# First two units behind both inner norms run on rows that are not yet divided by the root; the panels leave the gaps

**Trace summary.** How to read it: one execution, slowest core, us unless ns; L and a number is a source line. 1 busy time by engine, 2 the same in 40 slices (tenths; PEclk the granted TensorE clock), 3 DMA queues, 4 the chain that set the end, 5 groups by cost and what they waited for, 6 DMA issues and landing times. The chain is left out here.

```text
span 1317.4 us, 22659 instructions
## 1 busy us (share of the span) xinstructions
PE 1261.7 (96%) x9096; PEld 1155.2 (88%) x9096; DVE 769.7 (58%) x1326; ACT 619.2 (47%) x1070; POOL 206.7 (16%) x377
## 2 busy tenths in 40 slices
PE   6899999998999899999999999999989999999997
PEld 3799999997997777778998889888989979999997
DVE  1644445446885466675388786865566565555433
ACT  3433334334657555655356665554652343333342
POOL 4100000001550321220023222312400010000010
PEclk9899999999999999999999999999999989999998
DMA  9867778676433679985574366365335554454451
GB/s 304 241 191 243 229 235 247 197 216 204 129 97 128 216 262 328 331 267 147 171 204 129 115 182 199 109 197 161 107 101 174 173 180 147 154 160 120 144 152 41
DMA packets 258862, 241.56 MB, mean 183 GB/s; under 512 B 8607, under 2 KB 242479, under 8 KB 258710
## 3 DMA queue, kind: packets, MB, share of 16 engines
q1 hardware_dynamic: 249262, 211.03, 52.6%
q0 software_dynamic: 9024, 28.91, 6.6%
q10 hardware_dynamic: 472, 0.17, 0.1%
HBM read 209.88 MB, written 30.21 MB: 182 GB/s over the span
## 5 line engine op out<-in xcount | busy, mean ns | idle before, releaser
L2164 DVE TENSOR_TENSOR w_lo<-ring,w_hi 128x1024 fp32r<-128x1024 f32 (+1 forms) x264 | 336.6, 1276 | 409.4 <-ACT w_hi L1585 408.6
L1585 ACT ACTIVATE w_hi<-ring 128x1024 fp32r<-128x1024 f32 (+1 forms) x264 | 289.4, 1097 | 500.7 <-PE bank L863 493.5
L863 PE MATMUL bank<-u_hi,w_hi 128*128 128x320 f32 x1536 | 272.1, 320 | 10.2 <-ACT u_hi L1610 5.1
L863 PEld LDWEIGHTS bank<-u_hi,w_hi 128*128 128x128 f32 x1536 | 236.9, 191 | 26.0 <-issue 16.6
L863 PE MATMUL bank<-u_lo,w_hi 128*128 128x320 f32 x1536 | 257.9, 311 | 0.0
L863 PE MATMUL bank<-u_hi,w_lo 128*128 128x320 f32 x1536 | 257.0, 310 | 0.2
L863 PEld LDWEIGHTS bank<-u_lo,w_hi 128*128 128x128 f32 x1536 | 235.2, 189 | 0.0
L863 PEld LDWEIGHTS bank<-u_hi,w_lo 128*128 128x128 f32 x1536 | 233.7, 188 | 0.8 <-DVE w_lo L2164 0.7
L659 POOL TENSOR_TENSOR arena<-arena 128x320 f32<-128x320 f32 x24 | 20.9, 872 | 609.7 <-ACT arena L1597 597.2
L860 PE MATMUL aux<-ident,arena 128*128 128x128 f32 (+6 forms) x404 | 60.0, 277 | 16.4 <-ACT arena L1642 8.9
L860 PEld LDWEIGHTS aux<-ident,arena 128*128 128x128 f32 (+6 forms) x404 | 43.8, 143 | 29.7 <-issue 16.1
(11 more groups left out here) (370 smaller groups left out, 1508.3 us busy)
## 6 DMA issues: line engine op xcount, KB each, us to landing
ring<-in_w_in SPq DMA_DIRECT2D x52, 1024.0 KB, 5.4
ring<-in_ff_w SPq DMA_DIRECT2D x44, 1024.0 KB, 5.4
ring<-in_ada_w SPq DMA_DIRECT2D x36, 1024.0 KB, 7.8
ring<-in_ff_w SPq DMA_DIRECT2D x32, 704.0 KB, 4.7
arena<-in_state_mlstm_C SPq DMA_DIRECT2D x22, 512.0 KB, 6.2
out_s_C<-arena POOLq DMA_DIRECT2D x22, 512.0 KB, 6.0
ring<-in_w_pa SPq DMA_DIRECT2D x8, 1024.0 KB, 8.0
arena<-in_state_ssm SPq DMA_DIRECT2D x32, 256.0 KB, 4.1
```

Source lines behind the costliest of these rows:

```text
L863: return nc.tensor.matmul(dst, lhs, rhs, start=first, stop=last)
L1585: nc.scalar.activation(w_hi[v.split_no % 2][:, 0:v.kc, :], panel_part(v), ACT.Copy).then_inc(S["hi_done"], 1)
L2164: V.tensor_tensor(w_lo[r][:, 0:v.kc, :], panel_part(v), w_hi[r][:, 0:v.kc, :].bitcast(FP32), ALU.subtract)\
```

**Timings so far.**

| what | before |
|---|---|
| measured times, us | 1316.4 median (1316.11, 1316.4, 1320.11) |
| profiled execution: its own time, and its span, us | 1319.1, 1317.4 |
| TensorE busy | 1261.7 us (96%) |
| VectorE busy | 769.7 us (58%) |
| ScalarE busy | 619.2 us (47%) |
| GpSimd busy | 206.7 us (16%) |
| an ordinary unit of 24 matmuls on TensorE, from its start to the next one's (1053.69 to 1057.21) | 3.52 us |
| VectorE: one `w_lo`; the three taps of a convolution that it does | 1.22 us; 3 x 0.58 us |
| ScalarE: one `w_hi` | 1.06 us |

**Task.**

```
def _modulate(xn, shift, scale): return xn * (1 + scale) + shift
mod = silu(c) @ ada_w + ada_b                          # 1024 x 9216, one row per sequence (9 sequences)
sh1, sc1, g1, sh2, sc2, g2, sh3, sc3, g3 = split(mod, 9)
x = x + 0.5 * g1 * swiglu(_modulate(rmsnorm(x, norm_ff1), sh1, sc1), ff1)     # 1024 -> 2816 -> 1024
u = _modulate(rmsnorm(x, norm_mix), sh2, sc2)                                # first inner norm
q, k, v, ... = split(u @ w_in)                         # then mLSTM and Mamba-2 branches, merged
x = x + g2 * (merged @ w_out)
u = _modulate(rmsnorm(x, norm_ff2), sh3, sc3)                                # second inner norm
x = x + 0.5 * g3 * swiglu(u, ff2)
y = rmsnorm(x, final_norm)                             # all in float32; 256 prompt rows + 8 x 8 sample rows
```

**Modification.** The first two units behind each inner norm take `gain * x` as their input, tile by tile, without the division by the root of the mean square and without the shift. Their outputs are multiplied by the inverse root afterwards (`early_scaled`), and the shift's part of the product, `shift @ w`, is a product of its own (`shift_rows`, `shift_columns`) that is added (`early_shifted`). Units three and four (`normed_units`) are the first to use the normed rows. The high and low halves of `gain * x` are made during the product ahead of the norm (`gained_high`, `gained_low`). The last steps of the samples' rows go from VectorE to GpSimd. The three panels in each gap and the one in `out` are moved into `up1`, `down1` and `up2`. The convolutions of the first three `qk` units are put off to units 2 and 3 (`CONV_AT`).

```diff
-ADA_HEAD, ADA_GAP2, ADA_GAP3 = (4, 0, 5, 1, 6, 2, 7, 3), range(29, 32), range(33, 36)
-ADA_AFTER_UP = {q: (8 + 2 * i, 9 + 2 * i) for i, q in enumerate((5, 11, 17, 21, 27, 31, 37, 41))}
-ADA_AFTER_DOWN = {3: (24, 25), 7: (26, 27), 11: (28,)}
-ADA_AFTER_OUT = {3: 32}
-HIGH_AT = ((3, 3, 6, 6, 9, 9, 12, 12), tuple(range(2, 10)), tuple(range(2, 10)))
+ADA_HEAD = (4, 0, 5, 1, 6, 2, 7, 3)
+ADA_AFTER_UP = {q: (8 + 2 * i, 9 + 2 * i) for i, q in enumerate((5, 9, 15, 19, 25, 29, 33, 37, 41))}
+ADA_AFTER_DOWN = {3: (26, 27), 7: (28, 29), 11: (30, 31)}
+ADA_AFTER_UP2 = {9: (32, 33), 21: (34, 35)}
+ADA_LAST_DOWN = 31
...
+CONV_AT = {0: (), 1: (), 2: (0,), 3: (1, 2), 4: (3, 4)}
...
+            def gained_samples(n):
+                for kc in range(KD):
+                    pool.wait_ge(S["res_done"], before_gap(n, kc))
+                    nc.gpsimd.tensor_tensor(sequences(xg_s[n][:, kc, :]), sequences(x_t[:, kc, TP:T]),
+                                            gain[:, kc, 1:NSEQ].unsqueeze(2).to_broadcast([128, SB, ST]), ALU.mult).then_inc(S["us_ready"], 1)
+                    if 1 <= kc < KD - 1:
+                        pool.wait_ge(S["sq_ready"], n * KD + kc + 1)
+                        ins = nc.gpsimd.tensor_tensor(sq[:, 0, :], sq[:, 0, :], sq[:, kc, :], ALU.add)
+                        if kc < KD - 2:
+                            ch.link(ins)
+                        else:
+                            ins.then_inc(S["sq_summed"], 1)
+            def normed_samples(n, shift):
+                pool.wait_ge(S["inverse_ready"], inverse_at(n, 0))
+                pool.wait_ge(S["u_lo_ready"], gained_at(n, KD - 1))
+                ch.link(nc.gpsimd.tensor_tensor(xg_s[n][:, :, :], xg_s[n][:, :, :], rs[:, None, TP:T].to_broadcast([128, KD, TS]), ALU.mult))
+                nc.gpsimd.tensor_tensor(u_t[:, :, TP:T].rearrange("p k (b t) -> p k b t", t=ST), xg_s[n][:, :, :].rearrange("p k (b t) -> p k b t", t=ST),
+                                        mod[:, shift * KD:(shift + 1) * KD, 1:NSEQ].unsqueeze(3).to_broadcast([128, KD, SB, ST]), ALU.add).then_inc(S["us_ready"], 1)
...
+            def shift_rows(n, shift, u):
+                pe.wait_ge(slot_in[u.slot], u.arrivals)
+                pe.wait_ge(S["mod_read"], 4 * shift + 8)
+                if n == 2:
+                    pe.wait_ge(S["early_made"], early_at(1, 1))
+                w, columns = panel_dst(u), mod[:, :, :].rearrange("p q s -> p (q s)")
+                for kc in range(KD):
+                    g, first = kc % 4, NSEQ * (shift * KD + kc)
+                    ins = mm(aux[1][32 * g:32 * g + 32, 0:256], columns[:, first:first + 32], w[:, kc, :], kc < 4, kc >= 4)
+                ins.then_inc(S["shift_mm"], 1)
+            def shift_columns(n):
+                pe.wait_ge(S["early_put"], early_at(n, 1))
+                for j in range(2):
+                    ins = turn(aux[1][:, 256 + j * 128:384 + j * 128], bias_row[:, j * 128:(j + 1) * 128], 128)
+                ins.then_inc(S["shift_mm"], 1)
+            def dense_early(u, n):
+                bank, r, high, low = bank_of(u), u.split_no % 2, gained_hi[n], gained_lo[n]
+                if u.uses:
+                    pe.wait_ge(bank_free[u.bank], u.uses)
+                pe.wait_ge(S["hi_done"], u.split_no + 1)
+                for kc in range(KD - 1):
+                    pe.wait_ge(S["u_hi_ready"], gained_at(n, kc))
+                    mm(bank, w_hi[r][:, kc, :], high[:, kc, :], kc == 0, False)
+                for kc in range(KD - 1):
+                    pe.wait_ge(S["u_lo_ready"], gained_at(n, kc))
+                    mm(bank, w_hi[r][:, kc, :], low[:, kc, :], False, False)
+                shift_columns(n)
+                sum_squares_most(n)
+                sum_squares_last(n)
+                pe.wait_ge(S["lo_done"], u.split_no + 1)
+                for kc in range(KD - 1):
+                    mm(bank, w_lo[r][:, kc, :], high[:, kc, :], False, False)
+                kc = KD - 1
+                pe.wait_ge(S["u_hi_ready"], gained_at(n, kc))
+                mm(bank, w_hi[r][:, kc, :], high[:, kc, :], False, False)
+                mm(bank, w_lo[r][:, kc, :], high[:, kc, :], False, False)
+                pe.wait_ge(S["u_lo_ready"], gained_at(n, kc))
+                mm(bank, w_hi[r][:, kc, :], low[:, kc, :], False, True).then_inc(unit_done, 1)
+            def normed_units(us, n):
+                for i, u in enumerate(us):
+                    if u.uses:
+                        pe.wait_ge(bank_free[u.bank], u.uses)
+                    pe.wait_ge(S["hi_done"], u.split_no + 1)
+                    for kc in range(KD):
+                        pe.wait_ge(S["u_hi_ready"], high_at(n, kc))
+                        mm(bank_of(u), w_hi[u.split_no % 2][:, kc, :], u_hi[:, kc, :], kc == 0, False)
+                    if i == 0:
+                        pe.wait_ge(S["lo_done"], u.split_no + 1)
+                        for kc in range(KD):
+                            mm(bank_of(u), w_lo[u.split_no % 2][:, kc, :], u_hi[:, kc, :], False, False)
+                for i, u in enumerate(us):
+                    for kc in range(KD):
+                        pe.wait_ge(S["u_lo_ready"], low_at(n, kc))
+                        ins = mm(bank_of(u), w_hi[u.split_no % 2][:, kc, :], u_lo[:, kc, :], False, i == 0 and kc == KD - 1)
+                    if i == 0:
+                        ins.then_inc(unit_done, 1)
+                u = us[1]
+                pe.wait_ge(S["lo_done"], u.split_no + 1)
+                for kc in range(KD):
+                    ins = mm(bank_of(u), w_lo[u.split_no % 2][:, kc, :], u_hi[:, kc, :], False, kc == KD - 1)
+                ins.then_inc(unit_done, 1)
+            def early_units(n, name):
+                dense_early(st.at[name, 0], n)
+                dense(st.at[name, 1], gained_hi[n], gained_lo[n])
+                normed_units((st.at[name, 2], st.at[name, 3]), n)
...
-                    ada(u)
-                    pending.append(u)
-                else:
+                        shift_rows(1, 3, st.at["qk", 0])
                     pe.wait_ge(S["h_split"], KF // 2 if u.q == 0 else KF)
                     dense(u, ff_hi, ff_lo)
-            for v in pending:
-                mod_columns(v)
-            before = None
-            sum_squares_most(1)
-            for u in st.range(("ada", ADA_GAP2[0]), ("ada", ADA_GAP2[-1])):
-                ada(u)
-                if before:
-                    mod_columns(before)
-                if u.q == ADA_GAP2[0]:
-                    sum_squares_last(1)
-                before = u
+            early_units(1, "qk")
...
+            early_units(2, "up2")
+            for u in st.range(("up2", 4), ("up2", 2 * KF - 1)):
                 if u.name == "ada":
-                    ada(u)
+                    pending = panel(u, pending)
                 else:
-                    dense(u, m_hi, m_lo, late=S["merged"] if u.q == 0 else None)
-                if before and before.name == "ada":
-                    mod_columns(before)
-                before = u
-            sum_squares_most(2)
-            before = None
-            for u in st.range(("ada", ADA_GAP3[0]), ("ada", ADA_GAP3[-1])):
-                ada(u)
-                if before:
-                    mod_columns(before)
-                if u.q == ADA_GAP3[0]:
-                    sum_squares_last(2)
-                before = u
-            dense_two((st.at["up2", 0], st.at["up2", 1]), 2)
-            mod_columns(before)
...
-            def norm_high(n, shift):
-                act.wait_ge(S["xr_ready"], TILES_BEFORE[n])
+            def gained_high(n, kc):
+                nc.scalar.activation(gained_hi[n][:, kc, 0:TP], x_t[:, kc, 0:TP], ACT.Copy, scale=gain[:, kc, 0:1])
+                act.wait_ge(S["us_ready"], samples_at(n, kc))
+                copy(gained_hi[n][:, kc, TP:T], xg_s[n][:, kc, :]).then_inc(S["u_hi_ready"], 1)
+            def early_shifted(n, u):
+                act.wait_ge(S["early_made"], early_at(n, 2 + u.q))
+                shift = bias_cols[:, u.q, 0:1]
+                if u.name == "qk":
+                    row = pad[:, u.q, HIST:HIST + TP]
+                    nc.scalar.activation(row, row, ACT.Identity, bias=shift).then_inc(S["early_put"], 1)
+                    return
+                nc.scalar.activation(ff_a[:, u.q, 0:TP], ff_a[:, u.q, 0:TP], ACT.Silu, bias=shift)
+                nc.scalar.activation(ff_a[:, u.q, TP:T], ff_a[:, u.q, TP:T], ACT.Silu).then_inc(S["early_put"], 1)
+            def shift_row(n):
+                act.wait_ge(S["shift_mm"], shift_at(n, 1))
+                copy(bias_row, aux[1][:, 0:256]).then_inc(S["early_put"], 1)
+            def gap(n, shift, name):
+                us = [st.at[name, q] for q in range(4)]
+                root(n)
+                high_ahead(us[0], us[2])
+                tile_high(n, shift, 0)
+                tile_high(n, shift, 1)
+                act.wait_ge(S["us_ready"], samples_at(n, KD))
```

(150 more changed lines are left out.)

142 lines of the change are left out of this document (74 added, 68 removed).

**Predicted.** TensorE, busy 96% of the span, was taken to set the time. Gaining 2 us per norm gap, less part returned behind the first norm, saves about 4 us together: 1312.5 us predicted, range 1308 to 1317.

**Outcome.** Change in run time: +0.26%.

The changed kernel takes 1320.8 us (median of 10 runs, 1317.92 to 1323.98), the kernel before on the same chip 1317.73 us: ratio 1.0026, 95% interval 1.0014 to 1.0038. It is slower by about 3 us, where 4 us less were forecast. The profiled execution took 1319.9 us, its span is 1317.9 us.

A forecast was written before the change was run, and what follows sets the result against it.

The forecast's parts named there:

- Both gaps would take some 19 us for four units, 3.5 us of it loss: Behind both inner norms: four units, sums included, take about 19 us against 15.5 of pure work; 3.5 us loss, not 6.3.
- The fourth unit's high half comes last on ScalarE: Behind each inner norm: unit four's high half is last on ScalarE, within the 3.5 us of loss that stays.
- About 2 us of early outputs and a low half between the tiles on VectorE: VectorE behind each norm: 2 us of scaling outputs and a 1.2 us weight low half between scaled tiles and low halves.
- The shift's product costs 1 us: TensorE in each gap: the shift's product and its transposes cost about 1 us more, leaving 2 us gained per gap.
- Panels cost TensorE the same wherever they are: Panels moved out of the gaps: no change in TensorE's cost; three with transposes counted at about 3.9 us.
- VectorE's backlog behind the first norm takes part of the gain: Behind the first norm: VectorE, busy 36.7 of 40 us, owes three convolutions (1.75 us each); low-half waits return some gain.
- The strongest way to a slower kernel: VectorE's backlog holds TensorE some 6 us through `qk`, moved panels squeeze loads: about 1319 us; slower by over 0.3%: 0.12.

**Why the prediction was wrong.**

The main cause of the 3 us lost in place of 4 us won: at the second norm the order of work on ScalarE and VectorE makes the new scheme late in two places. The part of the kernel from the start of the product ahead of that norm to the end of the last product becomes 2.9 us longer (277.75 to 280.65 us), where 2 us less were forecast. With VectorE's residual (the addition of a unit's product to `x`) put ahead of its weight low halves in the product before the norm, and ScalarE's high half of the fourth weight put ahead of the early outputs, and nothing else touched, that part took 276.06 us and the whole kernel 0.9991 of the time before (0.9976 to 1.0006) in place of 1.0026 (1.0014 to 1.0038). In the four units behind that norm the late residual is worth 2.4 us and the late high half 1.0 us, both together 3.4 us, against the 22.9 us that they would take in the changed kernel at full clock (an estimate from two traces; the others are from one trace each); in the two traces that have both waits, a lower clock behind one of them added 1.0 and 1.5 us. Over many runs only the two edits together are clear of noise: each alone left the kernel at 1.0015 and 1.0014 of the time before, with intervals that overlap the changed kernel's.

- **Both gaps would take some 19 us for four units, 3.5 us of it loss.** Right at the first norm (19.7 us), wrong at the second (23.9). This is the step that failed. The forecast let the chain to the root start as long after the last matmul as before. In the product ahead of the second norm every unit ends in a residual, and the new high half of `gain * x` on ScalarE closes a ring with VectorE that turns in 4.04 us, against 3.52 us on TensorE (3.57 us without it, in the kernel before). The last residual ended 4.3 us behind the last matmul, not 1.15 us. At the first norm the product ahead has longer units (eleven matmuls a pass) and a residual only with every second of them, every 9.7 us, and the ring has time: the last residual ended 1.1 us behind the last matmul. Behind its first unit TensorE does not wait in the product ahead of the second norm, so no wait of TensorE there pointed at the ring; only the residual's distance from its unit does.
- **The fourth unit's high half comes last on ScalarE.** Seen, but counted alike at both norms. At the second, the early outputs need a table load (1.28 us) for their Silu, and TensorE waited 1.92 us there against 0.85 at the first norm.
- **About 2 us of early outputs and a low half between the tiles on VectorE.** Right as a mechanism: 1.4 us of outputs. With the outputs moved behind the low halves as well (and ScalarE's high half of the fifth weight ahead of the shift that is added to them), the four units at the second norm took 18.3 us and the kernel 0.9968 (0.9952 to 0.9985) of the time before. So with the engines beside TensorE in that order the scheme does save about the 4 us forecast, but by a shorter line on VectorE than the forecast counted on.
- **The shift's product costs 1 us.** Right: its 16 matmul records take 1.0 us from start to start, and the transposes 0.2 to 0.4.
- **Panels cost TensorE the same wherever they are.** Near enough: two with their transposes take 2.4 us between units, where 3.9 us were counted for three in a gap. In front of the first norm the three moved panels and the shift's product made the way longer by 5.0 us (from the third unit on, 255.34 to 260.34 us), and the gap was shorter by 6.2 us (four units, 25.9 to 19.7, without the gate products that stood between them before). That leaves 1.2 us there, not 2.
- **VectorE's backlog behind the first norm takes part of the gain.** Right, and in this trace it takes more than all of it: TensorE came 1.6 us early to the sums of the log gates, VectorE had the log gates ready 2.6 us later than before, TensorE waited 1.6 us, and then ran the next matmuls at a lower clock (0.50), so that it was 1.8 us behind at the next unit. With the sums, and VectorE's work that follows from them, moved one unit later, that wait went; 0.4 us came up at a low half and 1.2 us at the row ends, which that edit itself had made later, and the kernel took 1.0019 (1.0008 to 1.0030) of the time before. What the backlog costs by itself is not settled: no run here took it away.
- **The strongest way to a slower kernel** (6 us of backlog behind the first norm and loads squeezed by the moved panels, about 1319 us) came near in its number, by luck, as the main loss was elsewhere. The backlog cost 3.4 us in the one place above. The loads were squeezed: ScalarE's waits for weights of the feed-forward networks grew from 2.8 us (two) to 18.0 us (seven, all ahead of the first norm), but TensorE shows no wait there.

**What to carry to other kernels.**

When an engine gets new work per unit, add up the ring that it forms with its neighbours, not only its busy share: here VectorE was busy for 67% and ScalarE for 49% of the time, and their ring was still 0.5 us a unit too slow, which showed only when the next stage asked for the last result. Put what the next stage's chain needs (the residual, the next weight's high half, the low halves of the tiles) ahead of what only has to be done in time, such as the early outputs. And before counting time won ahead of a stage, look at the engine that is nearly full in it: here VectorE was busy for 40.4 of 46 us behind the first norm, and the 1.6 us won were handed back at the first value that TensorE needed from it. Before two traces are compared, see what the clock was in each: behind the same waits it made 1.0 to 1.5 us of difference, as much as one of the two edits.

**What was not expected of the hardware.**

- A wait of TensorE can cost nearly as much again behind it as it lasts, and not every time. Behind the same 1.9 us wait, sixteen matmuls took 3.66 us in one trace (granted clock 0.67) and 2.51 us in another with the same code there (1.00). Behind the wait at the log gates (1.6 and 1.7 us) eight took 2.50 us in the changed kernel (0.50, the lower level, 1.2 GHz) and 1.43 us in the one with the early outputs moved behind the low halves (1.00). The Trainium skill, page "TensorE: Matmul & The Clock Gate", Part 1, says that the clock is gated by how busy the array has been recently, between 1.2 and 2.4 GHz; these rows agree, in that the clock fell behind waits. Why it fell behind one and not behind the other no run here shows.
- GpSimd and VectorE hold each other up. GpSimd's sample rows (128x64) took 0.30 us as a median over 16, and 1.33 us where VectorE's low half of a weight, 1.22 us, began at the same time. The first of the eight scaled tiles took VectorE 1.17 us where it began while GpSimd normed the samples (until 1069.05 us), against 0.47 us as the median; so the first four took 2.35 us and the last four 1.66 us. The Trainium skill, page "SBUF — State Buffer", section "SBUF: two separate sides", says that the two engines share a pair of ports as an exclusive lock when VectorE reads two operands from SBUF and GpSimd reads SBUF too; the trace agrees. So moving the samples' last steps to GpSimd did not take all of their time off VectorE's line.
